# Sample attention: K of even sequences in the rooms of the split weights, V in three halves, the first two sequences of K issued during the last prompt attention

### Which function is being tuned?

```python
# sample side of the forgetting attention
past_k = cache_k[l][page_table].reshape(n_dec, n_pages * PAGE_SIZE, FOX_HEADS, FOX_DH)
past_v = cache_v[l][page_table].reshape(n_dec, n_pages * PAGE_SIZE, FOX_HEADS, FOX_DH)
...
kk = jnp.concatenate([pk, k_f], axis=1)
vv = jnp.concatenate([pv, v_f], axis=1)
lf_all = jnp.concatenate([plf.astype(jnp.float32), logf], axis=1)
D = jnp.cumsum(lf_all, axis=1)
# fox_attend
s = jnp.einsum('bqhd,bkhd->bhqk', qb, k) * scale
s = s + jnp.transpose(dqb, (0, 2, 1))[..., None] - dk_t
s = jnp.where(mask, s, -jnp.inf)
p = jax.nn.softmax(s, axis=-1)
o = jnp.einsum('bhqk,bkhd->bqhd', p, v)
```

### Which lines change?

K of sequences 0, 2, 4 and 6 goes to `key_room`, a tensor laid over `w_hi` and `w_lo`; K of the odd ones stays in the old buffer. V has a third half, in rows of `mix` that the recurrence writes later. K of sequence 0 is issued when the last projection of the prompt attention is done, and six pages of sequence 1 where six pages of sequence 0 were issued before. The split of the recurrence's first weight moves from the last prompt attention to the sixth sample sequence. Page numbers are read one at a time, in front of each load, and the loops over the sequences are written out on all engines.

```diff
+        with nc.sbuf_tensor("key_room", [P, 8, 512], F32) as key_room:
+            pass
         w_hi, w_lo = sb("w_hi", [P, 2, 1024], F32R), sb("w_lo", [P, 2, 1024], F32R)
...
         sK, sKT, sV = cut(0, NPG, FW), cut(4096, G, PAST), cut(8192, NPG, FW)
+        sV_third = mix[:, 6:8, :].rearrange("p a b -> p (a b)")[:, 0:NPG // 2 * FW].rearrange("p (t n) -> p t n", n=FW)
+        def key_page(b, t):
+            return sK[:, t, :] if b % 2 else key_room[:, t, :]
+        def value_page(b, t):
+            i = (2 * b + t // 4) % 3
+            return (sV[:, t % 4, :], sV[:, 4 + t % 4, :], sV_third[:, t % 4, :])[i]
+        VALUES_LANDED = 64 * (2 * NB // 3)
+        def values_landed(b, part):
+            return pool_landed[(2 * b + part) % 3], 64 * ((2 * b + part) // 3) + 64
...
# SyncE
+            def load_keys(b, first, last):
+                for t in range(first, last):
+                    page = sp.value_load(pages[0:1, bass.ds(b * NPG + t, 1)], min_val=0, max_val=NPHYS - 1)
+                    sp.dma_start(key_page(b, t), ck_v[bass.ds(page, 1), :, :].rearrange("a p n -> p (a n)"))\
+                        .then_inc(sk_landed[b % 2][t // (NPG // 2)], 16)
...
             sp.wait_ge(pages_landed, 16)
-            page = page_numbers(0)
+            sp.wait_ge(unit_done, U_HG)
+            load_keys(0, 0, NPG)
             sp.wait_ge(qk_split, G)
             sp.wait_ge(new_stashed, G)
             sp.wait_ge(tok_copied, 6 * G)
-            for t in range(6):
-                load_page(page, sK, ck_v, sk_landed, t)
+            load_keys(1, 0, 6)
...
-            for t in range(6, NPG):
-                load_page(page, sK, ck_v, sk_landed, t)
-            page = page_numbers(1)
+            load_keys(1, 6, NPG)
             for e in order:
                 sp.wait_ge(done_of[e], 2)
-            for part in range(2):
-                sp.wait_ge(sk_tr, 4 * part + 4)
-                load_pages(page, sK, ck_v, sk_landed, part)
-            with sp.Fori(1, NB - 1) as b:
-                page = page_numbers(b + 1)
+            for b in range(2, NB):
                 for part in range(2):
-                    sp.wait_ge(sk_tr, 8 * b + (4 * part + 4))
-                    past_waits(sp, "sp")
-                    load_pages(page, sK, ck_v, sk_landed, part)
+                    sp.wait_ge(sk_tr, 8 * (b - 2) + 4 * part + 4)
+                    load_keys(b, 4 * part, 4 * part + 4)
...
# GpSimd
-            value_pages(0)
-            with pool.Fori(1, NB) as b:
-                value_pages(b, after=True)
+            for b in range(NB):
                 for t in range(NPG):
...
+                    if t % 4 == 0 and 2 * b + t // 4 >= 3:
+                        pool.wait_ge(spv_half, 2 * b + t // 4 - 2)
+                    page = pool.value_load(pages[0:1, bass.ds(b * NPG + t, 1)], min_val=0, max_val=NPHYS - 1)
+                    pool.dma_start(value_page(b, t), cv_v[bass.ds(page, 1), :, :].rearrange("a p n -> p (a n)"))\
+                        .then_inc(values_landed(b, t // 4)[0], 16)
...
# ScalarE (VectorE alike, with lo)
-                        else:
+                        elif not (last and gg == 1 and j == 2):
                             hi(U_FOX, 6, it, 3 * gg + j + 1)
...
-            with act.Fori(0, NB - 1) as b:
-                sample(b)
-            sample(NB - 1, last=True)
+            for b in range(NB):
+                sample(b, last=(b == NB - 1))
+                if b == NB - 3:
+                    hi(U_FOX, 6, 1, 6)
...
# TensorE
-                        pe.wait_ge(sk_landed[t // 4], 64 * b + 64)
+                        pe.wait_ge(sk_landed[b % 2][t // 4], 64 * (b // 2) + 64)
...
-            sample(0, first=True)
-            with pe.Fori(1, NB - 1) as b:
-                sample(b)
-            sample(NB - 1, last_one=True)
+            for b in range(NB):
+                sample(b, first=(b == 0), last_one=(b == NB - 1))
```

More of the change, by code:

```diff
@@ L211, in build_layer @@
         pick_set, r_spread, r_copied = map(sem, ("pick_set", "r_spread", "r_copied"))
-        sk_landed, sv_landed = [sem("sk_landed0"), sem("sk_landed1")], [sem("sv_landed0"), sem("sv_landed1")]
+        sk_landed = [[sem(f"sk_landed_{home}{part}") for part in range(2)] for home in ("w", "k")]
+        pool_landed = [sem(f"pool_landed{i}") for i in range(3)]
         sq_ready, sk_tr, sk_copied_dve, sk_copied_act, ss_ready, smax_ready, sexp_ready = map(
@@ L228, in build_layer @@
             sem, ("br_ready", "br_read", "br_added", "mod_copied", "mod_tr", "mod_added", "c_spread"))
-        ada_rest_landed = [sem("ada_rest_landed0"), sem("ada_rest_landed1")]
         y_ready, y_sq, y_rstd, x1_ready, x1_sq, x1_rstd, rows_calc, rows_tr, rows_stored, rows_landed = map(
@@ L877, in _ @@
             pool.memset(sQ, 0.0).then_inc(pool_zeroed, 1)
-            def value_pages(b, after=None):
-                page = [pool.value_load(pages[0:1, bass.ds(b * NPG + t, 1)], min_val=0, max_val=NPHYS - 1)
-                        for t in range(NPG)]
+            for b in range(NB):
                 for t in range(NPG):
[L884 to L888, removed]
-            value_pages(0)
-            with pool.Fori(1, NB) as b:
-                value_pages(b, after=True)
+                    if t % 4 == 0 and 2 * b + t // 4 >= 3:
[3 more added lines that the diff above has]
+                        .then_inc(values_landed(b, t // 4)[0], 16)
             phase_end(pool, "pool", 3)
@@ L953, in _ @@
                 k, at = 2 * (i % 4), P * NM1 + 512 * (i // 4)
-                pool.dma_start(ada_rest[i % 2], ada_v[:, k:k + 2, at:at + 512]).then_inc(ada_rest_landed[i % 2], 16)
+                pool.dma_start(ada_rest[i % 2], ada_v[:, k:k + 2, at:at + 512]).then_inc(pool_landed[1 + i % 2], 16)
                 d = i // 4
@@ L1118, in rows_copy, with heads @@
                 ACTIVATE(r_rows[i % 2], bank(7, 0, P), ACT.Copy).then_inc(r_copied, 1)
-            def heads(it, first=False):
+            def heads(it, first=False, last=False):
                 for gg in range(2):
@@ L1169, in _ @@
             heads(0, first=True)
-            with act.Fori(1, G // 2) as it:
-                heads(it)
+            heads(1, last=True)
             act.wait_ge(lf_tr, 2)
@@ L1637, in _ @@
             heads(0, first=True)
-            with dve.Fori(1, G // 2) as it:
-                heads(it)
+            heads(1, last=True)
             dve.wait_ge(lf_tr, 1)
@@ L1708, in _ @@
             queries(1)
-            sample(0, first=True)
-            with dve.Fori(1, NB - 2) as b:
-                sample(b)
-            sample(NB - 2, before_last=True)
-            sample(NB - 1, last=True)
+            for b in range(NB):
+                sample(b, first=(b == 0), last=(b == NB - 1), before_last=(b == NB - 2))
+                if b == NB - 3:
+                    lo(U_FOX, 6, 1, 6)
             lo(U_HG, 4, 0, 1)
@@ L2290, in keys @@
                     for g in range(G):
-                        last = tr(bank((3, 6, 4, 5)[t % 4], P * g, P * g + P), sK[:, t, P * g:P * g + P], ident[:, :])
+                        last = tr(bank((3, 6, 4, 5)[t % 4], P * g, P * g + P), key_page(b, t)[:, P * g:P * g + P], ident[:, :])
                     last.then_inc(sk_tr, 1)
@@ L2342, in sample @@
                     if t % 4 == 0:
-                        pe.wait_ge(sv_landed[t // 4], 64 * b + 64)
+                        pe.wait_ge(*values_landed(b, t // 4))
                     last = by_pair(bank(7, 0, P), lambda g: sPT[:, t, 32 * g:32 * g + 32],
-                                   lambda g: sV[:, t, P * g:P * g + P], t == 0, False)
+                                   lambda g: value_page(b, t)[:, P * g:P * g + P], t == 0, False)
                     if t % 4 == 3:
@@ L2466, in mod_pair @@
                     d = 2 * it + dd
-                    pe.wait_ge(ada_rest_landed[i % 2], 32 * d + (16 * (i // 2) + 16))
+                    pe.wait_ge(pool_landed[1 + i % 2], 32 * d + (VALUES_LANDED + 16 * (i // 2) + 16))
                     if i == 0:
```

### What did one profiled run look like?

The page is one execution under the profiler, slowest core; times in us unless marked ns, Lnnn a source line. Parts: engine busy times, 40 slices in busy tenths (PEclk is TensorE's granted clock), DMA queues, the critical chain, the costliest instruction groups (busy, mean ns, idle before and its releaser), DMA issues.

```text
span 1908.8 us, 36545 instructions
## 1 busy us (share of the span) xinstructions
PE 1824.9 (96%) x14184; PEld 1649.2 (86%) x14184; DVE 1048.4 (55%) x1719; ACT 783.1 (41%) x1353; POOL 246.0 (13%) x387
## 2 busy tenths in 40 slices
PE   4999999788999999999999999999999999999997
PEld 2778878566888888888888779999999999999996
DVE  4654354453544553221112466767786878595967
ACT  5545445332432433111112334545555454545453
POOL 2221021232120111111010051000000020000001
PEclk9999999899999999999999999999999999999998
DMA  8111012496222022433333633333324363333334
GB/s 295 33 47 46 24 47 73 137 330 218 56 58 57 22 68 80 133 101 113 117 100 99 189 129 107 82 101 89 98 82 110 89 148 90 90 93 107 89 89 94
DMA packets 225687, 197.07 MB, mean 103 GB/s; under 512 B 11929, under 2 KB 198602, under 8 KB 224522
## 3 DMA queue, kind: packets, MB, share of 16 engines
q1 hardware_dynamic: 205776, 138.77, 25.0%
q0 software_dynamic: 16880, 50.61, 9.2%
q10 hardware_dynamic: 2890, 5.73, 0.8%
HBM read 176.01 MB, written 19.06 MB: 102 GB/s over the span
## 4 chain that ended last, share of the span: by engine, by line
PE 85%; DMA 3%; DVE 3%; issue 2%; ACT 2%; SPq 1%; POOL 1%; PEld 1%; ACTq 1%; POOLq 0%; DVEq 0%; PEldq 0%
PE psum L283 26%; PE psum L2620 20%; PE psum L2631 17%; PE psum L2499 5%; PE psum L2547 3%; PE psum L2230 2%; PE psum L2217 2%; PE psum L2297 1%; DMA work<-in_cache_k 1%; PE psum L2291 1%; PE psum L2472 1%; DMA work<-in_cache_v 1%; DMA w_raw<-in_w_out 1%; PE psum L2192 1%; PE psum L2193 1%
## 5 line engine op out<-in xcount | busy, mean ns | idle before, releaser
L2620 PE MATMUL psum<-h_hi,region_r 128*128 128x272 f32 x2048 | 344.1, 288 | 0.0
L2631 PE MATMUL psum<-region_r 128*128 128x272 f32 x2688 | 339.6, 288 | 0.7 <-DVE region_r L1994 0.4
L2631 PEld LDWEIGHTS psum<-region_r 128*128 128x128 f32 x2688 | 337.9, 188 | 1.6 <-DVE region_r L1994 0.6
L1951 DVE TENSOR_TENSOR region_r<-region,region_r 128x512 fp32r<-128x512 f32 x352 | 242.6, 691 | 152.8 <-ACT region_r L1345 150.4
L2620 PEld LDWEIGHTS psum<-h_hi,region_r 128*128 128x128 f32 x2048 | 291.3, 188 | 0.3 <-DVE region_r L1951 0.2
L1345 ACT ACTIVATE region_r<-region 128x512 fp32r<-128x512 f32 x352 | 220.5, 628 | 170.7 <-PE psum L2631 140.7
L283 PE MATMUL psum<-h_hi,w_hi 128*128 128x288 f32 (+1 forms) x1056 | 239.6, 335 | 2.3 <-issue 1.1
L283 PE MATMUL psum<-h_hi,w_lo 128*128 128x288 f32 (+1 forms) x1056 | 234.1, 330 | 0.0
L283 PE MATMUL psum<-h_lo,w_hi 128*128 128x288 f32 (+1 forms) x1056 | 233.9, 330 | 0.0
L2620 PE MATMUL psum<-h_lo,region_r 128*128 128x272 f32 x1024 | 211.9, 288 | 0.0
L283 PEld LDWEIGHTS psum<-h_hi,w_hi 128*128 128x128 f32 x1056 | 159.1, 189 | 26.9 <-issue 11.7
(11 more groups left out here) (390 smaller groups left out, 2516.5 us busy)
## 6 DMA issues: line engine op xcount, KB each, us to landing
region<-in_w_mlp_up SPq DMA_DIRECT2D x64, 512.0 KB, 5.4
region<-in_w_mlp_down SPq DMA_DIRECT2D x64, 512.0 KB, 5.1
w_raw<-in_w_in SPq DMA_DIRECT2D x44, 512.0 KB, 3.9
work<-in_cache_k SPq DMA_DIRECT2D x64, 256.0 KB, 5.7
work<-in_cache_v POOLq DMA_DIRECT2D x64, 256.0 KB, 5.0
work<-in_ada_w POOLq DMA_DIRECT2D x32, 512.0 KB, 4.4
work<-in_ada_w SPq DMA_DIRECT2D x8, 1024.0 KB, 18.0
out<-work POOLq DMA_DIRECT2D x12, 512.0 KB, 4.5
```

Of the source, the lines that this page charges most:

```text
L1951: v.tensor_sub(ring_lo[n % RING], weight_of(n), ring_hi[n % RING].bitcast(F32)).then_inc(mw_lo, 1)
L2620: last = mm(outs[half], w[n % RING][:, k, :], m[:, 4 * part + k, at:at + H], start=(part == 0 and k == 0 and w is ring_hi and m is h_hi), ...
L2631: done = mm(job_bank(FIRST_BANK[q] + i), w[n % RING][:, k, :], m[k][:, at, :], start=(k == 0 and w is ring_hi and m is high), stop=(k == 3 ...
```

### How long did it take before?

| | before |
|---|---|
| median of three runs | 1908.64 us |
| profiled execution, its time and its span | 1910.25 us, span 1908.8 us |
| TensorE matmuls (PE), busy | 1824.9 us, 96% |
| VectorE (DVE), busy | 1048.4 us, 55% |
| ScalarE (ACT), busy | 783.1 us, 41% |
| GpSimd (POOL), busy | 246.0 us, 13% |
| DMA, mean over the span | 103 GB/s |
| pages of K: 64 loads of 256 KB on SyncE's queue | 5.7 us to landing, median |
| pages of V: 64 loads of 256 KB on GpSimd's queue | 5.0 us to landing, median |

### What was expected?

Page arrival of K and V and TensorE's own work were taken to alternate as limits in the sample attention; 1908.6 - 6.4 (start) - 5.4 (pace) = 1896.8, taken as 1897.5 us, range 1892 to 1905.

### What happened to the run time?

Faster: a run takes 0.83% less time than it did.

The kernel became faster: 1894.18 us, median of four runs (1893.72 to 1895.49), against 1908.81 us for the kernel before (four runs, 1907.94 to 1910.39). The ratio on record is 0.9917, with a 95% interval from 0.9903 to 0.993; the medians are 14.6 us apart, and their quotient, 0.9923, lies inside that interval. The forecast was 1897.5 us.

The account below looks back on a forecast made before the run.

Parts of the forecast that it names:

- The start: Start of sample attention: loading K of two sequences during the prompt attention brings the first probability transposes 6.4 us earlier.
- The pace: Six following sample sequences: refills overlap work, so each takes 11.3 us instead of 12.2, saving 5.4 us.
- The allowance of 0.4 us a sequence for waits: Sample sequences: some waits stay, so 11.3 us a sequence is taken against TensorE's own 10.9 us.
- the limit of 11.1 us: K and V loads: a sequence's 4.19 MB at the DMA engines' busiest 379 GB/s takes 11.1 us.
- The way to a slower kernel: SyncE's K loads: at 2 us a page number, K comes every 16 us, time about 1925 us; slower's chance 0.08.
- The other way: Loops over the sequences: unrolled, they stall on code and act like slow page-number reads, towards a slower kernel.
- The moved split: Sample attention stage: the splits moved into it fall to ScalarE and VectorE, which have room; no size given.

### Why was the prediction right?

The forecast was 1897.5 us, 11.3 us less than before, and the kernel took 1894.18 us, 14.6 us less. The main cause is that K and V of the following sequences are there when TensorE wants them: in the stage the six sequences between the first and the seventh went from 12.2 to 10.87 us each, 8.1 us in all, and the time up to the first transposes of the probabilities from 21.7 to 17.0 us, 4.8 us. The forecast had 5.4 us for the first of these and 6.4 us for the second: one too small, the other too large, so that the sum came out closer than its two terms, which is luck. Another 1.5 us came from outside the stage.

- **The start was said to give 6.4 us by loading two sequences of K during the prompt attention.** The mechanism held: with the early loads taken away and everything else kept, the start went back from 17.0 to 21.0 us, the pace stayed, and the kernel took 1900.36 us. Of what was gained, about 1.7 us is clock: before, 16 transposes between two waits for K (2.94 and 1.42 us) took 3.63 us instead of 1.97, at a granted clock of 0.60 over 371 to 375 us. The size was too large by 1.6 us, though the forecast time of the first transposes of the probabilities, 371.3 us, was met (371.34), since this stage began 1.6 us earlier in that execution. What the sum left out is VectorE: between the scores of the first sequence and its copies of the second sequence's K it finds the maximum (1.29 us) and sets up the next queries, and the second half of the transposes waits 1.43 us for it.
- **The pace was said to fall to 11.3 us, just above TensorE's own 10.9 and DMA's 11.1 us.** It fell to 10.87 us, to TensorE's own work: 10.5 to 10.7 us in four of six sequences. The allowance of 0.4 us a sequence for waits was the mis-sized term; waits for V came to 0.2 us in all. Two smaller things were left out. The loops written out make a sequence without waits 0.18 us shorter (10.88 to 10.70), and the limit of 11.1 us was read too high: 379 GB/s was not the busiest stretch of that trace, which had 389 GB/s over 418 to 431 us, or 10.8 us for the 4.19 MB of a sequence. The engines then moved 366 to 385 GB/s from 392 to 431 us. The head start of K does not explain the pace: without the early issue, the six sequences still took 10.85 us each, at 383 to 387 GB/s.
- **What the waits cost before.** The product with V waited 1.4 to 2.0 us in every second sequence, 5.1 us in all. Behind one of the three waits TensorE's clock fell too: the granted clock was 0.87 of full speed over 418 to 431 us, a mixture of its two levels of 2.4 and 1.2 GHz, and 32 transposes behind a wait of 1.97 us took 5.38 us instead of 3.71. With these, that one wait cost 3.6 us. The other two, of 1.68 and 1.43 us, had no slow transposes behind them. The Trainium skill says in "TensorE: Matmul & The Clock Gate" (Part 1) that the gate is set by how busy the array has been; the trace agrees, with the clock at 1.00 over the same stretch once the wait was gone. It does not follow that every such wait slows the clock: with V put back in two halves, a wait of 1.91 us left the 32 transposes at 3.71 us.
- **Which part did it.** With V back in two halves, K in two rooms, six sequences took 4.4 us more and three waits for V returned (3.8 us); the time was 1899.97 us. With K back in one buffer, and so without its early issue, V in three halves, the kernel took 1918.82 us, 1.0042 of the kernel before: eight waits for K, 19.9 us. With both undone and only the loops written out and the split moved, it took 1910.68 us, where it had been (ratio 1.0001), with waits of 7.9 us for V and 4.9 us for K. So the parts don't add up: K's second room is the one without which nothing is won, and V's third half, with its page numbers read one at a time, pays only beside it. The Trainium skill says in "DMA: Bandwidth & Descriptors" (Issuing engines are not separate DMA queues) that loads issued by different engines run on the same 16 DMA engines; this agrees with the run with K in one buffer, where V's loads on GpSimd's queue and K's on SyncE's together kept the engines full (share 1.03 over 418 to 431 us). There K's last pages landed up to 11.6 us after their issue; with both parts undone, the two such landings in the chain that ended last took 10.1 and 8.6 us. That V's deeper queue is what lengthened them is not shown by itself.
- **The way to a slower kernel was a page number read in front of each load, if that cost 2 us a page.** It cost about half: SyncE issued eight pages in 8.0 to 8.8 us, GpSimd one in 1.15 us, both inside the 10.9 us that a sequence takes. The other way, written-out loops that stall, is not seen: the loops alone left the time at 1.0001.
- **The moved split was said to find room on ScalarE and VectorE.** Nearly: the sequence that has it took 11.45 instead of 10.7 us, because the subtraction (1.13 us on VectorE) stood ahead of a copy of K.
- **What stays open.** The stage accounts for 13.1 of the 14.6 us. The rest lies before and behind it in the traces, and its cause stays open; it is of the size by which single runs of one kernel differ (1907.94 to 1910.39 us).

### What carries over to other kernels?

Where two streams of loads feed one loop, compare three numbers a round: the work of the engine that must not wait, the bytes over the best rate seen in the trace, and the time from the release of a buffer to the landing of its refill. Here the first two were 10.7 and 10.8 us, and the third, with K in one buffer, reached 14.0 us. So depth was missing: a buffer more for each stream let the compute engine set the pace, and a head start took the wait out of the start. Deepen the streams together: here V's deeper buffer alone made the kernel slower (1918.82 against 1910.68 us), although V was waited for too.

### What did the runs show of the hardware?

- With K and V being loaded, one core's DMA engines moved 366 to 389 GB/s over 13 us, with their share at 1.00 to 1.04.
- Reading a page number directly ahead of its load made GpSimd's issue 1.15 us a page, of which the issue instruction is 0.54; with eight numbers read ahead, eight pages took 4.64 to 4.73 us, about 0.59 each.
- A short wait of TensorE can cost up to 1.7 us more than its length, but not every one does. With K in one buffer, waits of 2.57 to 4.80 us were followed by 16 transposes in 3.62 to 3.68 us at a granted clock of 0.50 to 0.53 (four times); a wait of 3.00 us was followed by 16 in 1.97 us at 1.00.
